# A hybrid attention and convolution trunk layer on 8 cores: scaling and squares of the convolution's outputs on ScalarE instead of GpSimd

### What is the reference?

```python
def rmsnorm(x, g):
    xf = x.astype(jnp.float32)
    y = xf * lax.rsqrt(jnp.mean(xf * xf, axis=-1, keepdims=True) + EPS) * g.astype(jnp.float32)
    return y.astype(x.dtype)

hn = rmsnorm(x, g_norm1)
q, k, v, gb, gc, hc = split(hn @ w_in)          # 3 x 1024 attention, 3 x 1024 convolution columns
o_attn = stick_breaking_blocks(rmsnorm(q, g_q), [k_past, rmsnorm(k, g_k)], [v_past, v], P)
u = gc * hc
padded = jnp.concatenate([conv_past, u], axis=1)
conv = conv_w[0] * padded[:, 0:T] + conv_w[1] * padded[:, 1:T + 1] + conv_w[2] * padded[:, 2:T + 2]
o_conv = gb * conv
mix = jnp.concatenate([rmsnorm(o_attn, g_attn_out), rmsnorm(o_conv, g_conv_out)], axis=-1)
x = x + mix @ w_out
h2 = rmsnorm(x, g_norm2)
x = x + (silu(h2 @ w_gate) * (h2 @ w_up)) @ w_down
```

### What does the change do?

ScalarE makes the scaled copy and the square of every convolution tile, at the end of the iteration in which VectorE gates the tile. GpSimd keeps the copies of the convolution's state and the running sum. ScalarE's square waits for GpSimd's sum of the tile before (`s_csum`), as the buffer `osqc` is single. The first group of the output projection's convolution half (`oc`, 0) may not start before iteration `at_g[23] + 2`.

```diff
@@ the schedule of fill groups
                         soon[gi["root", 0]] = part_at[0] + 1
                         soon[gi["root", 1]] = part_at[1] + 1
+                    if kind == "conv" and i == 71:
+                        soon[gi["oc", 0]] = at_g[23] + 2
@@ GpSimd, conv_out(c)
                 if c >= 1:
                     pool.wait_ge(s_csum, c)
-                pool.tensor_scalar(out=mixC[:, g, ti * 384:ti * 384 + n], in0=oc32[b][:, :n], scalar1=gcT[:, g:g + 1], scalar2=None,
-                                   op0=ALU.mult)
-                pool.tensor_tensor(out=osqc[:, :n], in0=oc32[b][:, :n], in1=oc32[b][:, :n], op=ALU.mult).then_inc(s_csq, 1)
                 pool.wait_ge(s_csq, c + 1)
@@ ScalarE
+            def conv_scale(c):
+                g, ti = work[c]
+                n = 384 if ti < 2 else 320
+                act.wait_ge(s_co, c + 1)
+                act.activation(out=mixC[:, g, ti * 384:ti * 384 + n], in_=oc32[c % 2][:, :n], func=AF.Copy, scale=gcT[:, g:g + 1])
+                if c >= 1:
+                    act.wait_ge(s_csum, c)
+                act.activation(out=osqc[:, :n], in_=oc32[c % 2][:, :n], func=AF.Square).then_inc(s_csq, 1)
@@ ScalarE, end of iteration it, ahead of residual(mo) and sigmoid(f)
+                for c in range(24):
+                    if at_g[c] == it:
+                        conv_scale(c)
```

### Where does the old version spend its time?

The page is one execution under the profiler, slowest core; times in us unless marked ns, Lnnn a source line. Parts: engine busy times, 40 slices in busy tenths (PEclk is TensorE's granted clock), DMA queues, the critical chain, the costliest instruction groups (busy, mean ns, idle before and its releaser), DMA issues.

```text
span 2238.0 us, 39932 instructions; the slowest of 8 cores (2215.1 to 2238.0 us)
## 1 busy us (share of the span) xinstructions
PE 2090.6 (93%) x13518; PEld 1240.4 (55%) x13665; DVE 969.3 (43%) x2123; ACT 821.0 (37%) x1481; POOL 405.6 (18%) x512
## 2 busy tenths in 40 slices
PE   5799999989999998785999998899999999999999
PEld 4344444444656665332444445677776666666666
DVE  3344443431267787685777764533333333100000
ACT  3455555433555555463777763311111111000000
POOL 1000000001034444574222223411110000000000
PEclk9999999999999999897999999999999999999999
DMA  9744434336478998588778765997786542345541
GB/s 190 186 128 132 119 112 123 103 87 125 84 114 138 156 147 146 105 183 161 123 134 145 133 113 123 205 163 133 133 144 116 102 76 39 101 118 133 138 120 49
DMA packets 119606, 284.15 MB, mean 127 GB/s; under 512 B 16368, under 2 KB 54640, under 8 KB 112752
## 3 DMA queue, kind: packets, MB, share of 16 engines
q0 software_dynamic: 43296, 160.45, 42.1%
q1 hardware_dynamic: 76112, 121.14, 20.4%
HBM read 398.44 MB, written 43.53 MB: 197 GB/s over the span
## 4 chain that ended last, share of the span: by engine, by line
PE 81%; DMA 9%; DVE 4%; issue 3%; ACT 2%; POOL 1%; another core or an unknown queue 0%; DVEq 0%; SPq 0%; ACTq 0%; POOLq 0%
PE bk L1567 10%; PE pS L1555 10%; PE bk L783 10%; PE pS L778 9%; PE pS L1585 8%; PE bk L925 8%; PE bk L1585 7%; PE bk L898 5%; DMA reg<-w_outc 4%; PE pS L791 2%; PE pS L811 2%; DMA reg<-x_ctx 2%; PE bk L915 1%; PE bk L719 1%; PE bk L838 1%
## 5 line engine op out<-in xcount | busy, mean ns | idle before, releaser
L1567 PE MATMUL bk<-hown,big 128*128 128x288 bf16 (+1 forms) x1664 | 244.8, 300 | 0.5 <-DMA big<-w_upc 0.5
L1555 PE MATMUL pS<-hown,big 128*128 128x288 bf16 (+1 forms) x1648 | 241.3, 300 | 1.5 <-ACT hown L1593 0.6
L778 PE MATMUL pS<-mix,reg 128*128 128x512 bf16 x953 | 220.8, 381 | 6.3 <-DVE reg L1144 4.9
L783 PE MATMUL bk<-reg,mix 128*128 128x512 bf16 x999 | 223.9, 380 | 1.3
L1555 PEld LDWEIGHTS pS<-hown,big 128*128 128x128 bf16 x1664 | 162.7, 98 | 65.8 <-issue 0.9
L1567 PEld LDWEIGHTS bk<-hown,big 128*128 128x128 bf16 x1664 | 162.8, 98 | 65.7 <-issue 0.8
L1609 ACT ACTIVATE big<-big 128x288 f32<-128x288 f32 (+1 forms) x104 | 49.0, 472 | 398.1 <-DVE big L1652 390.6
L925 PE MATMUL bk<-hown 128*128 128x512 bf16 x730 | 185.5, 381 | 1.0 <-issue 0.2
L1088 ACT ACTIVATE reg<-bk 128x512 bf16<-128x512 f32 (+3 forms) x209 | 104.1, 498 | 221.1 <-PE bk L838 191.8
L1585 PE MATMUL pS<-reg,mix 128*128 128x288 bf16 x1408 | 175.1, 286 | 0.0
L1070 ACT ACTIVATE reg<-pS 128x1024 bf16<-128x1024 f32 (+3 forms) x209 | 171.4, 821 | 6.3 <-PE pS L814 4.9
(11 more groups left out here) (167 smaller groups left out, 2848.9 us busy)
## 6 DMA issues: line engine op xcount, KB each, us to landing
reg<-x_ctx SPq DMA_DIRECT2D x30, 1024.0 KB, 6.2
big<-w_gatec POOLq DMA_DIRECT2D x44, 512.0 KB, 6.2
big<-w_upc POOLq DMA_DIRECT2D x44, 512.0 KB, 8.4
mix<-w_downc POOLq DMA_DIRECT2D x16, 1408.0 KB, 11.2
reg<-w_inc POOLq DMA_DIRECT2D x36, 512.0 KB, 12.1
reg<-w_outc POOLq DMA_DIRECT2D x32, 512.0 KB, 8.9
hown<-w_upc POOLq DMA_DIRECT2D x28, 512.0 KB, 6.9
reg<-k_keep SPq DMA_DIRECT2D x48, 256.0 KB, 6.3
```

The source lines that it names most:

```text
L778: ins = pe.matmul(out[:, :w_], lhsT=wk[a][:, k, :], rhs=hT[t % 2][:, k, :w_] if t < 8 else hown[:, k, 1040:1104], start=k == 0, stop=k == 15)
L783: ins = pe.matmul(out[:R, :], lhsT=lhs, rhs=wv[half][:, k, :], start=k == 0, stop=k == 15)
L1555: ins = pe.matmul(pA[k % 2][:, :n], lhsT=wg[f % 3][:, kc, :], rhs=rhs, start=kc == 0, stop=kc == 15)
L1567: ins = pe.matmul(pC[k % 2][:, :n], lhsT=wu[f % 3][:, kc, :], rhs=rhs, start=kc == 0, stop=kc == 15)
```

### How fast was the old version?

| what | value |
|---|---|
| profiled execution | 2239.53 us, span of the slowest core (core 6) 2238.0 us |
| busy over the span: PE, DVE, ACT, POOL | 2090.6, 969.3, 821.0, 405.6 us |
| 760 to 860 us, of 100 us: PE, DVE, ACT, POOL busy | 96.54, 80.24, 56.60, 48.30 us; granted clock 1.00 |
| 960 to 1060 us: PE, DVE, ACT, POOL busy | 65.38, 68.01, 50.06, 57.50 us; granted clock 0.88 |
| 1160 to 1260 us: PE, DVE, ACT, POOL busy | 97.63, 71.18, 71.95, 23.76 us; granted clock 1.00 |
| chain that ended last, by engine | PE 81%, DMA 9%, DVE 4%, issue 3%, ACT 2%, POOL 1% |

### What happened to the run time?

The kernel needs nearly the same time, 0.43% less.

The changed kernel took 2233.05 us (median) against 2243.57 us for the kernel before on the same chip: ratio 0.9957, 95% interval 0.9942 to 0.9972, so 9.6 us less (6 to 13). Run again on another chip beside the kernel before it gave 0.9970 (0.9958 to 0.9981). It is faster; 2236 us had been forecast, in a range of 2228 to 2244.

What follows compares the result with a forecast made beforehand. The prediction took TensorE to set the pace during the convolution and to limit later iterations. It added 2 us for the convolution stretch and 3.4 us for the schedule, about 5.5 us, giving 2236 us, range 2228 to 2244.

Steps and rivals of the forecast that it cites:

- Faster by 5.5 us, 2236 us: Whole kernel: about 2 us from the convolution stretch plus 3.4 us from the schedule; chance 0.54 of faster by over 0.2%.
- GpSimd's own 55.8 us: Convolution, 24 tiles: two operations leave GpSimd, 33.6 and 22.2 us, none on the path as TensorE hardly waits for it.
- gains a little: Convolution: VectorE gains, since its 0.43 us product took 0.97 us while GpSimd was adding; no gain in us was given.
- the wait of 72.8 us behind TensorE's triangle product: Convolution: ScalarE's idle time before its exponential, 57 waits of 1.3 us; should mostly absorb some 26 us of added work.
- the strongest way to a slower kernel: Convolution: ScalarE's added 1.1 us delays each tile's exponential, half reaching TensorE, 12 us, about 2248 us; chance of slower 0.13.
- The balance of the stretch in which the convolution runs: About 640 to 916 us: GpSimd's relief, ScalarE's added work and VectorE's little gain together give 1 to 3 us gained.
- The hold lets two attention iterations under the transfer, worth 3.4 us: After the last convolution group: two iterations, some 1.7 us of TensorE work each, run during the 6.31 us w_outc wait.
- Later weight transfers can swallow part of it: Later in the output-projection stage: weight transfers can take back part of the schedule's 3.4 us; no size was given.

### Why was the prediction right, and where its terms were off?

**What made the kernel faster.** Two causes of about the same size, each shown by a run. The gains below are of a die's slowest core: the slowest of four cores, over the dies with a granted clock of 0.98 or more, against the kernel before on the same chip.

- The schedule. TensorE takes its instructions in order, and the first matmul of the output projection stood still for its weights (6.3 us on the slowest core) or for the last running sum, 4.4 us in the mean of the cores, with attention behind it. Held back, it lets three attention iterations run under the transfer, and in the changed kernel the wait is 0 on all cores. With only this hold put into the old kernel the time was 0.9984 (0.9975 to 0.9994) of before, and a die's slowest core ended 4.5 ± 0.7 us sooner (2.0 ± 0.5 us in the mean of the four). TensorE's clock goes with it: from 895 to 945 us it was at the lower of its two levels, 1.2 GHz, for 11.8 us in the mean of the cores before, and for 6.8 us with the hold alone. How much of the gain is the wait and how much the clock was not separated.
- The relief of GpSimd. With the two operations on it, GpSimd slowed VectorE's two-input operations down (469 ns against 349 ns for one kind of addition). With about as much work on buffers that nobody uses given back to GpSimd in the changed kernel, and nothing else altered, a die's slowest core ended 4.5 ± 0.9 us later (2.9 ± 0.7 us in the mean of the four), and the ratio to before was 1.0005 (0.9973 to 1.0036) beside 0.9970 (0.9958 to 0.9981). That VectorE is slowed is shown, and that the time comes back with GpSimd's load; the way from the one to the other is shown in part, as TensorE's wait for VectorE's product of the weights differs by 1.3 us.
- A cost, perhaps. The kernel with the whole change and GpSimd's load given back has the hold and gained 2.1 us, where the hold alone gained 4.5 us: 2.4 us (with a standard error of about 1) are left for ScalarE's added work, the main other thing that it has. This is a difference between two comparisons, on two chips; ScalarE's cost was not run by itself, and by the mean of a die's four cores nothing is left for it (2.0 us gained in both).

The sum, 4.5 + 4.5 - 2.4 = 6.6 us, is by its making the gain of the changed kernel on the last chip, so it proves nothing by itself; the first comparison's ratio has 9.6 us, with 6 as its lower bound.

**Point by point.**

- *Faster by 5.5 us, 2236 us.* Right in direction; the measured gain was 9.6 us in one comparison and 6.7 in another, so the forecast was on the low side of both.
- *GpSimd's own 55.8 us are not on the path.* Right as far as waits go: TensorE hardly waited for GpSimd. But they had a price through VectorE, of which the prediction said that it "gains a little": 4.5 ± 0.9 us by the run that gave the load back.
- *ScalarE's added work is mostly absorbed in the wait of 72.8 us behind TensorE's triangle product.* It measured 26.0 us, as forecast, and the wait fell by 11.8 us; by the runs it cost 2.4 ± 1 us (slowest core) or nothing (mean), nowhere near the 12 us that the prediction gave as the strongest way to a slower kernel.
- *The balance of the stretch in which the convolution runs is 1 to 3 us gained.* By size right, or a little small: the move to ScalarE on top of one and the same hold of one iteration was worth 3.1 ± 1.1 us (5.8 us gained with it, 2.7 without, on two chips). The prediction gave VectorE's gain and ScalarE's cost no figures of their own. With 4.5 and 2.4 us both would be larger than its words say, and that they nearly cancel to its figure is luck.
- *The hold lets two attention iterations under the transfer, worth 3.4 us.* The mechanism was right and the count was not: it is three iterations. The last tile is gated one iteration after the one in which the first projection group used to stand, and the hold counts from the gate. The hold alone measured 4.5 ± 0.7 us (3.6 by the ratio), which is hardly to be told from 3.4. At the prediction's 1.7 us each, three iterations would be 5.1 us, and that sum has neither the new wait for v_keep (1.2 us, from 0.2) nor the clock in it.
- *Later weight transfers can swallow part of it.* Not settled. TensorE's waits for w_outc from 890 to 1070 us, mean of eight cores, were 19.2 us before, 3.7 of them ahead of the first projection matmul; 17.1 with the hold alone (0.1 ahead of the first); 13.4 and 15.1 in two profiles of the changed kernel (none). The later ones thus went from 15.5 to 17.0 with the hold and to 13.4 or 15.1 with the whole change, which is scatter as much as effect.

The Trainium skill says in "SBUF — State Buffer", section "SBUF: two separate sides", that VectorE and GpSimd share a port pair that is locked for a whole instruction, also by a VectorE operation with two SBUF inputs against a GpSimd one that reads SBUF, and that the later one blocks fully. The traces agree where GpSimd adds: a VectorE product of 128x512 that takes 0.42 us took 1.08 us when it started 0.18 us into a GpSimd addition of 0.97 us, and ended 0.29 us after it. They do not where GpSimd scales: the same product, started 0.31 us into a scaling of 1.26 us, took 0.67 us and ended 0.28 us before it, so it was slowed but did not wait for the scaling's end.

### What carries over to other kernels?

Where an engine takes its instructions in order, look at what stands behind a wait for a transfer: work that is ready and moved ahead of the wait was worth 4.5 us here, but only as much of it as the transfer covers (with three iterations ahead of it the kernel gained, with seven it took as long as before). Asking for the transfer earlier is not the same: it gained nothing that could be told, as TensorE then waited for another transfer and for the running sum. Look at the granted clock behind the wait as well: here the first work behind it took nearly twice as long (2.34 against 1.24 us for five matmuls). And price an operation on GpSimd by what it does to VectorE's two-input operations beside it, not by its own idle time.

### What did the runs show that was not expected?

- The hold helps the slowest core more than the mean one. The slowest core of a die's four ended 4.5 us sooner and the mean of the four some 2 us (2227.3 to 2225.3). The wait it removes was longest, 5.2 to 6.3 us, on the three cores that ended last in the kernel before, and these also had TensorE at its lower clock level longest, 14 to 17 us from 895 to 945 us; why the transfers took longest there was not tested.
- The same scaled copy, f32 to bf16, 128x384: 1.40 us on GpSimd and 0.59 us on ScalarE; the square 0.93 and 0.49 us.
- GpSimd's running sum, unchanged, also became quicker with the other two operations gone: 1089 to 983 ns.
